# Three buffers instead of four for the rounded high halves of the expert weights, and the split order moved with them

**Trace summary.** One profiled execution on the slowest core, in us unless ns is written; L12 is line 12 of the kernel. 1 busy time (PEld: TensorE's weight loads), 2 busy tenths in 40 slices (PEclk: granted clock), 3 DMA queues, 4 the chain that ended last, 5 costly groups with the idle time before them and its releaser, 6 DMA issues.

```text
span 1889.6 us, 26284 instructions
## 1 busy us (share of the span) xinstructions
PE 1759.6 (93%) x10380; PEld 1538.7 (81%) x10380; DVE 1523.4 (81%) x1286; ACT 1221.1 (65%) x948; POOL 130.7 (7%) x134
## 2 busy tenths in 40 slices
PE   6997999999999999988899999999999999999996
PEld 6976799999899999977787777877778777787775
DVE  4767565668665667556789999999999999999997
ACT  4444444443243335535488888989889898898885
POOL 1155000000000001241000000000000000000000
PEclk9997999999999999998899999999999999999999
DMA  6520344554434545332499999999999999999994
GB/s 256 193 101 1 134 162 172 200 214 179 176 128 172 199 190 211 125 145 94 185 387 427 427 429 428 428 429 428 429 429 428 428 429 428 429 428 429 429 428 185
DMA packets 40645, 544.13 MB, mean 288 GB/s; under 512 B 4624, under 2 KB 4752, under 8 KB 5904
## 3 DMA queue, kind: packets, MB, share of 16 engines
q1 hardware_dynamic: 40592, 543.39, 70.0%
HBM read 542.33 MB, written 1.05 MB: 288 GB/s over the span
## 4 chain that ended last, share of the span: by engine, by line
PE 64%; DMA 15%; ACT 6%; issue 6%; DVE 6%; POOL 2%; DVEq 0%; POOLq 0%; ACTq 0%; SPq 0%
PE psum L1247 18%; DMA ring<-in_w 14%; PE psum L951 12%; PE psum L801 9%; PE psum L961 6%; PE psum L1261 4%; PE psum L861 4%; ACT arena_r L1629 3%; PE psum L844 2%; PE psum L1276 2%; PE psum L1215 1%; DVE ring_r L2103 1%; POOL arena L2274 1%; DVE ring_r L1697 1%; PE psum L920 1%
## 5 line engine op out<-in xcount | busy, mean ns | idle before, releaser
L2103 DVE TENSOR_TENSOR ring_r<-ring,arena_r 128x4096 fp32r<-128x4096 f32 x192 | 847.6, 4422 | 21.9 <-ACT arena_r L1629 19.2
L1629 ACT ACTIVATE arena_r<-ring 128x4096 fp32r<-128x4096 f32 x188 | 682.5, 3630 | 72.3 <-DMA ring<-in_w 69.7
L1247 PE MATMUL psum<-arena_r,stream_r 128*128 128x512 f32 x1024 | 410.9, 401 | 11.8 <-DVE stream_r L2190 9.4
L1247 PE MATMUL psum<-ring_r,stream_r 128*128 128x512 f32 x1024 | 403.5, 394 | 0.0
L1247 PEld LDWEIGHTS psum<-arena_r,stream_r 128*128 128x128 f32 x1024 | 195.2, 191 | 56.4 <-DVE ring_r L2103 11.5
L1442 ACT ACTIVATE arena_r<-ring 128x3072 fp32r<-128x3072 f32 x40 | 110.9, 2773 | 188.3 <-DMA ring<-in_ffn 188.3
L1247 PEld LDWEIGHTS psum<-ring_r,stream_r 128*128 128x128 f32 x1024 | 195.0, 190 | 39.2
L951 PE MATMUL psum<-arena_r 128*128 128x256 f32 x672 | 190.2, 283 | 0.0
L951 PE MATMUL psum<-stream_r,ring_r 128*128 128x256 f32 x672 | 190.1, 283 | 0.0
L951 PE MATMUL psum<-stream_r,arena_r 128*128 128x256 f32 x672 | 190.1, 283 | 0.0
L1276 PE MATMUL psum<-arena_r 128*128 128x512 f32 x512 | 161.0, 396 | 11.5 <-DVE arena_r L2225 10.7
(11 more groups left out here) (316 smaller groups left out, 2700.6 us busy)
## 6 DMA issues: line engine op xcount, KB each, us to landing
ring<-in_w SPq DMA_DIRECT2D x192, 2048.0 KB, 12.9
ring<-in_ffn SPq DMA_DIRECT2D x44, 1536.0 KB, 6.4
ring<-in_w_in SPq DMA_DIRECT2D x8, 2048.0 KB, 8.1
ring<-in_in_w SPq DMA_DIRECT2D x7, 2048.0 KB, 13.0
ring<-in_out_w SPq DMA_DIRECT2D x7, 2048.0 KB, 8.0
ring<-in_l_in SPq DMA_DIRECT2D x8, 1536.0 KB, 8.4
ring<-in_proj SPq DMA_DIRECT2D x2, 2048.0 KB, 8.4
ring<-in_misc SPq DMA_DIRECT2D x1, 1632.0 KB, 8.7
```

The lines of the kernel that those rows point to most:

```text
L1247: last = mm(dst, xg[:, k, :], b[:, k * D_EXPERT:(k + 1) * D_EXPERT], start=(k == 0 and b is u_hi), stop=(k == KD - 1 and b is u_lo))
L1629: A(w_hi[u % HI_SLOTS], ring[:, MOE_SLOT[at], :], ACT.Copy).then_inc(m_hi, 1)
L2103: V.tensor_tensor(ring_r[MOE_SLOT[u % NM]][:, :], raw, w_hi[u % HI_SLOTS].bitcast(F32), ALU.subtract).then_inc(m_lo, 1)
```

**Timings so far.**

| what | value |
|---|---|
| time, median of 3 (range) | 1893.85 us (1891.41 to 1894.48) |
| profiled execution: time, span | 1891.41 us, 1889.6 us |
| granted TensorE clock, mean | 0.976 |
| busy: PE, DVE, ACT | 1759.6 (93%), 1523.4 (81%), 1221.1 (65%) us |
| chain that ended last: PE, DMA, ACT, DVE | 64%, 15%, 6%, 6% |
| HBM read | 542.33 MB |

**Task.**

```python
def hier_moe(h, w_group, b_group, w_expert, b_expert, w1, w3, w2):
    ...
    g_prob = jax.nn.softmax((hf @ w_group) + b_group, axis=-1)
    g_w, g_idx = lax.top_k(g_prob, 1)                  # one group of 8
    ...
    top_v, top_i = lax.top_k(e_sel, TOP_K)             # two experts of it
    gate = (g_w * jax.nn.softmax(top_v, axis=-1)).reshape(-1)
    ...
    def expert_block(args):                            # D 1024, D_EXPERT 512
        xb, e = args
        return (jax.nn.silu(xb @ w1[e]) * (xb @ w3[e])) @ w2[e]
    ...
```

**Change tried.** One of the four high-half buffers goes (the arena shrinks by 3840 words, and with it move the places of the high halves of the SwiGLU layers, which count from its end). Ahead of the loop only two units are split instead of four (high) and three (low). In the loop ScalarE rounds unit u+2 at the start of its turn u, before the copies of unit u; VectorE makes the low half of u+2, not u+3, in its turn u. The high half of u+2 has to wait until TensorE has ended unit u-1. The scratch size that the program is built with goes back to its default.

```diff
--- before.py
+++ after.py
@@ -59,7 +59,7 @@
 
 SLOTS = 6
 SLOT = 4096
-HI_SLOTS = 4
+HI_SLOTS = 3
 FFN_RING = 4
 FFN_WORDS = 3072
 
@@ -67,7 +67,7 @@
 PI = 3.1415925
 TWO_PI = (6.28125, 0.0019350051879882812, 3.019915981956753e-07)
 ROUND = 12582912.0
-ARENA = 22016
+ARENA = 18176
 STAT = 1056
 LOG1P = [1 / (2 * k + 1) for k in range(8, 0, -1)]
 
@@ -360,13 +360,13 @@
 
         arena_at[0] = 0
         y_lo = carve(D, of=arena_r)
-        last_hi, first_w_hi, second_w_hi = (carve(SLOT, of=arena_r) for _ in range(HI_SLOTS - 1))
+        last_hi, first_w_hi, second_w_hi = (carve(SLOT, of=arena_r) for _ in range(HI_SLOTS))
+        w_hi = [first_w_hi, second_w_hi, last_hi]
         sel_g = carve(NT, P)
         sel_gT = carve(T, of=arena_r)
         h_raw = carve(2, 2, D_EXPERT)
         act_e, mid_e = carve(NE, CAP), carve(NE, CAP)
         hT = carve(3, NE, P, of=arena_r)
-        w_hi = [first_w_hi, second_w_hi, carve(SLOT, of=arena_r), last_hi]
         fold_g = part(w_router[:, :, :].rearrange("p a b -> p (a b)"), 0, (PER_GROUP, CAP))
         xg, y_hi = part(stream_r, KD * T, (KD, P)), part(stream_r, KD * T + KD * P, (D,))
         stat_at[0] = 48
@@ -1609,10 +1609,8 @@
             act.wait_ge(*O.ready("ps3"))
             first_hi(0)
             first_hi(1)
-            first_hi(2)
             square(5, added("out2"))
             norm_T(5)
-            first_hi(3)
             act.wait_ge(r_sub, 1)
             A(g_exp[:, :, :], g_exp[:, :, :], ACT.Exp).then_inc(r_exp, 1)
             act.wait_ge(r_sub, 2)
@@ -1642,6 +1640,16 @@
                 with act.Fori(0, N_GROUPS) as g:
                     n = act.snap(p * N_GROUPS + g)
                     for u, (kind, e) in enumerate(MOE):
+                        if u + 2 < NM:
+                            if u == 0:
+                                act.wait_ge(landed[MOE_SLOT[2]], n * (16 * PER_SLOT) + (MOE_BASE[2] + 16))
+                                act.wait_ge(m_unit, n * NM)
+                                A(w_hi[2], ring[:, MOE_SLOT[2], :], ACT.Copy).then_inc(m_hi, 1)
+                            else:
+                                split_hi(u + 2, n)
+                        else:
+                            with act.If(n + 1 < passes * N_GROUPS):
+                                split_hi(u + 2, n)
                         if kind != "w2":
                             act.wait_ge(m_unit, n * NM + (u + 1))
                             A(h_raw[:, e % 2, 0 if kind == "w1" else 1, :], psum[:, H1_BANK if kind == "w1" else H3_BANK, :],
@@ -1657,16 +1665,9 @@
                         if u == GATHERED_AT:
                             with act.If(g < N_GROUPS - 1):
                                 gathered(n + 1)
-                        if u + HI_SLOTS < NM:
-                            split_hi(u + HI_SLOTS, n)
-                        elif u < NM - 1:
-                            with act.If(n + 1 < passes * N_GROUPS):
-                                split_hi(u + HI_SLOTS, n)
                     act.wait_ge(m_unit, n * NM + NM)
                     for i in range(2):
                         A(y_hi[:, i * 512:(i + 1) * 512], psum[:, Y_BANK[i], :], ACT.Copy).then_inc(m_y_hi, 1)
-                    with act.If(n + 1 < passes * N_GROUPS):
-                        split_hi(NM - 1 + HI_SLOTS, n)
             square("last", lambda tc: (moe_done, 1))
 
 
@@ -2111,7 +2112,6 @@
                 dve.wait_ge(rstd_ready, NT * NORMS[5] + tc + 1)
                 V.scalar_tensor_tensor(xn[:, tc, :], x[:, tc, :], rstd[:, NORMS[5], tc:tc + 1], norm_row[:, :],
                                        ALU.mult, ALU.mult).then_inc(x_rows, 1)
-            split_lo(2, 0)
 
             def per_token(v, n):
                 return v.unsqueeze(2).to_broadcast([P, NT, n])
@@ -2209,11 +2209,11 @@
                 with dve.Fori(0, N_GROUPS) as g:
                     n = dve.snap(p * N_GROUPS + g)
                     for u, (kind, e) in enumerate(MOE):
-                        if u + 3 < NM:
-                            split_lo(u + 3, n)
+                        if u + 2 < NM:
+                            split_lo(u + 2, n)
                         else:
                             with dve.If(n + 1 < passes * N_GROUPS):
-                                split_lo(u + 3, n)
+                                split_lo(u + 2, n)
                         if u in FOLD_AT:
                             dve.wait_ge(m_hT_lo, n * PER_GROUP + (FOLD_AT[u] + 1))
                             dve.wait_ge(m_silu, n * PER_GROUP + (FOLD_AT[u] + 1))
@@ -2449,7 +2449,7 @@
 
     given = {name: np.asarray(a) for name, a in inputs.items()}
     arrays = {name: np.ascontiguousarray(a) for name, a in layout(given).items()}
-    nc = bacc.Bacc("TRN2", target_bir_lowering=False, num_devices=1, dynamic_dma_scratch_size=1024)
+    nc = bacc.Bacc("TRN2", target_bir_lowering=False, num_devices=1)
     d = {name: nc.dram_tensor(f"in_{name}", arrays[name].shape, mybir.dt.from_np(arrays[name].dtype),
                               kind="ExternalInput").ap() for name in IN_NAMES}
     out = nc.dram_tensor("out", (T, D), F32, kind="ExternalOutput").ap()
```

**Predicted.** The prediction took the expert stage's loads as the limit, before and after. Its sum was 1893.85 - 1.9 (router) + 2.5 (end) = 1894.5 us; it forecast 1894.8 us, range 1889 to 1907.

**Effect.** Change in run time: +1.2%.

The changed kernel takes 1917.57 us (median; 1916.09 to 1918.80) where the kernel before takes 1893.73 us: the ratio is 1.0124, with a 95% interval of 1.0111 to 1.0136. It is 23.8 us slower, and lies above the range of the prediction, 1889 to 1907 us.

What follows compares the result with a forecast made beforehand.

Steps and rivals of the forecast that it cites:

- the longest turn: Expert loop, three buffers: the longest buffer turn, with one fold, takes 14.0 us for three units against 14.7 of loads.
- The queue of loads as a reserve: Expert stage: 8 us of queued loads (12.9 issue to landing, 4.9 transfer) stand between TensorE's delay and an idle DMA.
- The way to slower that was named: Expert groups: VectorE (1.2 us spare in 118) idles 3 us each; eight groups about 2 us longer each, 1910 us.
- The main forecast: Whole kernel: 1894.8 us, loads staying the limit; chances 0.20 faster, 0.44 within 0.2%, 0.36 slower.
- The router: At the router: unit 2's low split, holding VectorE after the router's matmuls, goes; loads resume 1.87 us earlier.
- The end: At the end: the last high split stands behind the last silu; 1 to 4 us added, say 2.5.
- The moved places: SwiGLU layers: the moved places of the high halves count as nothing.

**Why the prediction was wrong.**

**What made the kernel slower.** With one unit less between rounding and matmul, VectorE runs dry in each group of experts. Its idle time in a group grows from 1.9 to 5.0 us beside 115.3 us of work, so that a group takes 120.30 us instead of the 117.48 us that its loads take. Of the 23.8 us between the medians that is most: from the first group to the end of the program the two profiled executions differ by 23.2 us, 19.8 of them in seven group lengths. Most of the idle time, 3.6 us, lies at one place: behind unit 19 of the group's 24 TensorE gathers the token rows of the next group (3.9 us), multiplies unit 20 and folds the last expert (1.75 us); ScalarE's silu waits for that fold, the rounding of unit 23 stands behind the silu, and VectorE behind the rounding. With the gather of the changed kernel put two units later and nothing else touched, a group took 117.71 us and the kernel 1902.1 us. The 8.4 us that are left over the kernel before lie almost all outside the steady groups: in the profiled executions the loop began 5.5 us later, and from the start of the last group to the end it took 4.9 us longer. Why the last group did so was not tried.

**Buffer or order: both.** With the fourth buffer given back and the order left, a group took 120.32 us and the kernel 1913.8 us. With three buffers and the rounding put ahead of the copy and the silu, it took 120.47 us and 1919.3 us. In the first the rounding stood behind the silu in ScalarE's queue, which waited 4.96 us for the last fold; in the second it waited for TensorE to leave a buffer, 138.3 us over the whole loop. Either of the two is enough to hold rounding to three units ahead of TensorE. With both the buffer and ScalarE's old order, and only VectorE's part of the change made, it took 117.49 us and 1892.0 us. A further order with three buffers, VectorE one unit further ahead as well, took 129.7 us and 1988.5 us. Whether some other order would do with three buffers and the gather in its old place stays open.

**The step that failed: the longest turn.** A high-half buffer goes round from the unit that leaves TensorE over rounding and subtraction to the matmuls of the unit three later. The prediction took the longest such way to be one with a fold in it, 14.0 us for three units against 14.7 us of loads, and so let the loads stay the limit. That way was sized well: in the middle of a group the silus of two such folds followed each other by 14.18 us (1251.75 to 1265.93), and VectorE lost only 0.4 us in each of these stretches. But TensorE's program has more than units and folds. The two folds at the end of a group stand only two units apart, and the gather stands between them: the silus of these two folds were 13.17 us apart (1280.11 to 1293.28) for two units, whose loads take 9.8. The gather was in the trace of the kernel before, 22.1 us of matmuls in six groups:

```profile
L1286 PE MATMUL psum<-arena,xn 128*128 128x64 f32 x192 | 22.1, 273 | 0.0
```

The sum left it out because the loop was taken from one unit with a fold, not from each of the 24.

**The queue of loads as a reserve.** The prediction counted on 8 us of queued loads (12.9 us from issue to landing, less 4.9 us of transfer) to stand between a lag of TensorE and an idle DMA. The loss returned in each group, and the queue didn't pay for it: the loads' time from issue to landing fell from 12.9 to 10.5 us and their rate in a group from 428 to 419 GB/s. The groups of 117.5 to 117.7 us show 428 to 429 GB/s, with the DMA engines' busy share at 1.01.

**The way to slower that was named** had the right mechanism, VectorE idle 3 us in a group and about 2 us lost in each. Measured were 5.0 and 2.8 us. The 1.2 us that it gave VectorE to spare were read off a stretch of 118 us, 0.5 us more than a group; in a group of its own length VectorE had 1.9 us. The main forecast, ahead of it, rests on the step that failed; it also stands 0.3 us above its own sum of 1894.5 us, and nothing accounts for that.

**The router.** The prediction took 1.87 us off, in which VectorE was still in the low split of unit 2 after the router's matmuls. From the router's first matmul to the first group it was 19.2 us before and 16.4 to 16.5 us in three runs without that split: 2.7 us. How much of it reaches the end isn't shown: with VectorE's part of the change alone the loop began 2.6 us earlier, but the result of the last group came only 1.0 us earlier, and the median moved within its interval. In the profile of the changed kernel the router's matmuls ran at a granted clock of 0.50 (each window of about 1 us from 925.90 to 933.00 us), took 7.12 instead of 3.81 us, and hid it.

**The end.** The prediction added 2.5 us there, because the last rounding now stands behind the last silu. From the start of the last group to the end of the program the changed kernel was 3.4 us longer. But behind VectorE's last product (L2225) both kernels took 18.2 us, so that all of it lies within the last group; and with VectorE's part alone, ScalarE's order as before, the same stretch was 3.9 us longer. The size agrees, the reason isn't shown: that term came near by luck.

**The moved places** were counted as nothing, without a reason, and this term failed too. With the smaller arena the last high half of the SwiGLU layers overlaps the place of the next weights' high half, and in the chain that rounding starts right behind a unit of the SwiGLU layer, for which ScalarE waits 1.95 us in its timeline; with four buffers the same rounding (699.08 us) has no such wait:

```profile
696.25 2.76 PE psum L961 x12
...
699.11 3.63 ACT arena_r L1384
```

From an earlier split of ScalarE (at 478.75 us) to this one it is 220.3 to 220.4 us in the four kernels with the small arena and 218.3 to 218.7 us in the three with the large one. From the same earlier split to the router's first matmul it is 447.2 to 447.6 us against 444.1 to 444.4: about 3 us. The places were not changed alone. With the larger arena and the fourth buffer given back together, a group took 120.32 us, as long as without them, and the kernel 1913.8 instead of 1917.6 us: that is of this size, but the intervals of the two overlap.

**What to carry to other kernels.**

How far ScalarE ran ahead was here the smaller of what the buffers allowed and what its program order allowed: giving back one without the other left a group at 120.3 to 120.5 us. So look at what the engine waits for (a buffer's release, or an earlier instruction of its own queue). When lookahead is cut, walk every turn of the loop, above all those with extra work on the engine that releases the buffer, and compare the worst with the pace: the mean had room here (VectorE was idle for 1.9 us in a group) where a single turn had not (13.17 us for two units whose loads take 9.8). On an engine that was busy for 98% of a group's time, 3.1 us of new idle time cost 2.8 us; and moving the extra work to another turn can be cheaper than a buffer: here it took 15.5 us off.

**What had not been expected of the hardware.**

The same 32 router matmuls took 3.81 us at a granted clock of 1.00 and 7.12 us where it had fallen, to 0.59 from 925 to 930 us and 0.50 from 930 to 935 us; in windows of about 1 us it was 0.50 in each from 925.90 to 933.00 us. TensorE had been idle for 2.0 us just ahead of them, in the slow case as in the one with four buffers. In the profiles where they began at 921.97, 922.11, 924.76 and 925.50 us they took 3.81 us, in those where they began at 925.95, 926.21 and 926.32 us, 7.12 us. The clock fell in the first ones as well, only behind these matmuls: with four buffers it was 1.00 from 925 to 930 us and 0.59 from 930 to 935 us. What sets the moment at which the clock falls was not tried; the 3.3 us between the two are more than the change was to gain at this place.
